# Splitting off the last expert of a 32-expert MoE layer, and moving one norm tile's statistics to ScalarE

**Trace summary.** One profiled execution on the slowest core, in us unless ns is written; L12 is line 12 of the kernel. 1 busy time (PEld: TensorE's weight loads), 2 busy tenths in 40 slices (PEclk: granted clock), 3 DMA queues, 4 the chain that ended last, 5 costly groups with the idle time before them and its releaser, 6 DMA issues.

```text
span 1202.1 us, 14771 instructions
## 1 busy us (share of the span) xinstructions
PE 1095.6 (91%) x6307; PEld 499.4 (42%) x6307; DVE 303.3 (25%) x558; ACT 156.9 (13%) x260; POOL 23.2 (2%) x30
## 2 busy tenths in 40 slices
PE   4999999988999999999999988899999889999885
PEld 1777887644333343333333333333333333333332
DVE  4167654392112111111111111111111111111113
ACT  1201323042001011100110011001100110010001
POOL 0000400010000000000000000000000000000000
PEclk9999999988999999999999999999999999999998
DMA  9988739557999999999999999999999999999993
GB/s 371 347 299 314 268 114 379 220 226 306 380 430 426 427 429 427 427 429 429 429 429 429 428 428 428 430 428 429 429 429 427 429 428 430 427 429 429 430 427 152
DMA packets 55110, 461.86 MB, mean 384 GB/s; under 512 B 6558, under 2 KB 8222, under 8 KB 29354
## 3 DMA queue, kind: packets, MB, share of 16 engines
q1 hardware_dynamic: 50816, 458.24, 91.7%
q10 hardware_dynamic: 4266, 3.21, 0.9%
HBM read 460.39 MB, written 1.05 MB: 384 GB/s over the span
## 4 chain that ended last, share of the span: by engine, by line
DMA 48%; PE 48%; DVE 2%; ACT 1%; SPq 0%; issue 0%; DVEq 0%
DMA ring<-w_up 24%; PE bank L1255 23%; DMA ring<-w_gate 22%; PE bank L1091 9%; PE bank L1281 3%; PE bank L1240 3%; PE bank L1187 2%; DMA ring<-w_in 2%; PE bank L1173 2%; PE bank L1083 2%; PE bank L1275 1%; PE bank L1125 1%; PE bank L1141 1%; PE bank L1070 0%; PE bank L1262 0%; PE bank L1099 0%
## 5 line engine op out<-in xcount | busy, mean ns | idle before, releaser
L1255 PE MATMUL bank<-ring,feat_region 128*64 128x512 f32 x3040 | 676.8, 596 | 68.0 <-DMA ring<-w_up 44.2
L1255 PEld LDWEIGHTS bank<-ring,feat_region 128*64 128x64 f32 x3040 | 208.5, 137 | 511.1 <-issue 388.0
L1091 PE MATMUL bank<-feat_region,ring 128*128 128x256 f32 x512 | 115.1, 384 | 2.5 <-DMA ring<-w_in 2.5
L1091 PEld LDWEIGHTS bank<-feat_region,ring 128*128 128x128 f32 x512 | 98.0, 192 | 21.0 <-issue 5.3
L924 DVE TENSOR_TENSOR gate_region<-bank,row_region 128x512 f32<-128x512 f32 x32 | 22.1, 692 | 313.2 <-PE bank L1255 313.2
L907 DVE TENSOR_SCALAR gate_region<-bank 128x512 f32<-128x512 f32 x32 | 22.1, 692 | 235.9 <-PE bank L1262 235.9
L642 ACT ACTIVATE ln_tok<-bank 128x256 f32<-128x256 f32 x32 | 12.3, 385 | 515.0 <-PE bank L1247 515.0
L919 DVE TENSOR_SCALAR acc_region<-bank 128x512 f32<-128x512 f32 x32 | 22.1, 692 | 209.5 <-PE bank L1262 209.5
L1281 PE MATMUL bank<-gate_region,ln_tok 64*128 64x512 f32 x264 | 65.6, 615 | 0.8 <-DVE gate_region L924 0.8
L1240 PEld LDWEIGHTS bank<-row_region,gate_region 128*128 128x128 bf16 x1584 | 56.3, 118 | 20.4 <-issue 20.1
L1240 PE MATMUL bank<-row_region,gate_region 128*128 128x64 bf16 x1584 | 59.9, 199 | 0.0
(11 more groups left out here) (185 smaller groups left out, 501.7 us busy)
## 6 DMA issues: line engine op xcount, KB each, us to landing
ring<-w_gate SPq DMA_DIRECT2D x64, 2048.0 KB, 32.1
ring<-w_down SPq DMA_DIRECT2D x64, 2048.0 KB, 35.4
ring<-w_up SPq DMA_DIRECT2D x62, 2048.0 KB, 35.2
ring<-w_in SPq DMA_DIRECT2D x9, 2048.0 KB, 11.7
ring<-w_ada SPq DMA_DIRECT2D x8, 2048.0 KB, 13.6
ring<-w_ada SPq DMA_DIRECT2D x8, 1024.0 KB, 15.6
ring<-w_o SPq DMA_DIRECT2D x2, 2048.0 KB, 10.2
ring<-w_pool_out SPq DMA_DIRECT2D x1, 2048.0 KB, 9.7
```

Source lines behind the costliest of these rows:

```text
L1091: last = nc.tensor.matmul(dst[:, q * S:(q + 1) * S], w[:, k, f * P:(f + 1) * P], u_t[:, k, :], start=k == 0, stop=k == KT - 1)
L1255: last = nc.tensor.matmul(dst[hf * CAP:(hf + 1) * CAP, :], lhs(k0 + k), tiles[k][:, hf * HALF:(hf + 1) * HALF], start=first and k == 0, st ...
```

**Timings so far.**

| what | value |
|---|---|
| time, median of 3 runs | 1205.24 us (1203.68 to 1205.49) |
| profiled execution: its time / its span | 1203.96 us / 1202.1 us |
| PE (TensorE matmul) busy | 91% |
| DVE (VectorE) / ACT (ScalarE) busy | 25% / 13% |
| granted TensorE clock, mean | 0.99 |
| share of the chain that ended last: DMA / PE / DVE / ACT | 48% / 48% / 2% / 1% |
| rate of the loads by 40ths of the span | 371 and 347 GB/s in the first two, 426 to 430 from the thirteenth on |
| idle time of PE before the expert streams (L1255) | 68.0 us, of which 44.2 us ended by a landing of w_up |

**Reference program.**

```python
def clamped_swiglu_expert(xb, wg, bg, wu, bu, wd, bd):
    g = xb @ wg + bg
    up = xb @ wu + bu
    g = jnp.minimum(g, SWIGLU_LIMIT)
    up = jnp.clip(up, -SWIGLU_LIMIT, SWIGLU_LIMIT)
    h = g * jax.nn.sigmoid(SWIGLU_ALPHA * g) * (up + 1.0)
    return h @ wd + bd
...
        u2 = layer_norm(x) * (1.0 + scale2) + shift2
        ffn = moe_ffn(u2, w_router[l], b_router[l], w_gate[l], b_gate[l], w_up[l], b_up[l],
                      w_down[l], b_down[l])
        x = layer_norm(DN_ALPHA * x + (1.0 + gate2) * ffn, ln2_g[l], ln2_b[l])
```

**Modification.** The last of the 32 experts is written out behind the loop, whose last three experts are written out too. Its six units are loaded in 2, 2, 2, 4, 2 and 4 pieces, each with a semaphore of its own. TensorE gathers no tokens for an expert behind it. The bias of the up projection is added between the two up units. The clamp and product that give `h` are done in two halves of 256 columns, as are the combine of the expert before, the transposes of `h` and ScalarE's copies of them; the second half of the transposes goes to bank 7. The final combine of TensorE stands ahead of its branch. For the final norm, ScalarE computes sum and sum of squares of the second tile from banks 2 and 3, now one PSUM tensor; VectorE keeps the statistics of the first. Parts of the diff left out here: new semaphores, and inside the branch the saving of the result banks and their return.

```diff
+PIECES = (2, 2, 2, 4, 2, 4)
...
+        total, neg_mean, squares = small[:, 24:25], small[:, 25:26], small[:, 26:27]
...
-        bank = [ctx.enter_context(nc.psum_tensor(f"bank{b}", [P, HALF], F32)) for b in range(8)]
+        bank2_3 = ctx.enter_context(nc.psum_tensor("bank2_3", [P, 2 * HALF], F32))
+        bank = [bank2_3[:, (b - 2) * HALF:(b - 1) * HALF] if b in (2, 3) else
+                ctx.enter_context(nc.psum_tensor(f"bank{b}", [P, HALF], F32)) for b in range(8)]
...
+        last_h_banks = (G_BANK[:, 0:S], M_BANK[:, 0:S])
...
-            with sp.Fori(1, TURNS) as i:
+
+            def load_unit(i, n):
+                sp.wait_ge(pe_unit_used, i * (BODY * UNITS) + (n - SLOTS + 1))
+                sp.dma_start(expert_view(n - EXTRA), expert_source(i * BODY + n // UNITS, n % UNITS)) \
+                  .then_inc(slot_landed[RING[(n - EXTRA) % SLOTS]], 16)
+
+            with sp.Fori(1, TURNS - 1) as i:
                 for n in range(BODY * UNITS):
-                    sp.wait_ge(pe_unit_used, i * (BODY * UNITS) + (n - SLOTS + 1))
-                    sp.dma_start(expert_view(n - EXTRA), expert_source(i * BODY + n // UNITS, n % UNITS)) \
-                      .then_inc(slot_landed[RING[(n - EXTRA) % SLOTS]], 16)
+                    load_unit(i, n)
+            for n in range((BODY - 1) * UNITS):
+                load_unit(TURNS - 1, n)
+            for k in range(UNITS):
+                n = (BODY - 1) * UNITS + k
+                sp.wait_ge(pe_unit_used, (TURNS - 1) * (BODY * UNITS) + (n - SLOTS + 1))
+                for q in range(PIECES[k]):
+                    rows = slice(q * (4 // PIECES[k]), (q + 1) * (4 // PIECES[k]))
+                    sp.dma_start(expert_view(n - EXTRA)[:, rows, :], expert_source(NE - 1, k)[:, rows, :]) \
+                      .then_inc(piece_landed[k][q], 16)
...
-            with act.Fori(0, TURNS) as i:
-                for j in range(BODY):
+            def expert_copies(i, experts):
+                for j in range(experts):
...
+            with act.Fori(0, TURNS - 1) as i:
+                expert_copies(i, BODY)
+            expert_copies(TURNS - 1, BODY - 1)
+            act.wait_ge(scatter_t_done, NE)
+            nc.scalar.activation(scatter_t[:, (NE - 1) % 2], M_BANK[:, 0:S].rearrange("p (t n) -> p t n", t=NT),
+                                 ACT.Copy).then_inc(scatter_t_ready, 1)
+            act.wait_ge(gate_min_ready, NE)
+            nc.scalar.activation(sig, gate_min, ACT.Sigmoid, scale=SWIGLU_ALPHA).then_inc(sig_ready, 1)
+            for q in range(2):
+                act.wait_ge(last_h_t_done, q + 1)
+                nc.scalar.activation(h_t[:, 2 * q:2 * q + 2, :],
+                                     last_h_banks[q].rearrange("p (c n) -> p c n", c=2), ACT.Copy) \
+                  .then_inc(last_h_t_ready, 1)
...
-            for t in range(NT):
-                act.wait_ge(final_moments, t + 1)
-                nc.scalar.activation(std[:, t:t + 1], moments[:, t, 1:2], ACT.Sqrt, bias=eps).then_inc(final_std, 1)
+                act.wait_ge(ovf_pe, 6 * CHUNKS * NE + 2)
+            n_final = [0]
+
+            def final(ins):
+                n_final[0] += 1
+                ins.then_inc(act_final, 1)
+                act.wait_ge(act_final, n_final[0])
+
+            act.wait_ge(combined, 2 * NT)
+            final(nc.scalar.activation(feat_region[:, 0:D], bank2_3[:, :], ACT.Copy, accum_out=total))
+            final(nc.scalar.activation(neg_mean, total, ACT.Identity, scale=-1.0 / D))
+            act.wait_ge(final_moments, 1)
+            nc.scalar.activation(std[:, 0:1], moments[:, 0, 1:2], ACT.Sqrt, bias=eps).then_inc(final_std, 1)
+            final(nc.scalar.activation(feat_region[:, 0:D], bank2_3[:, :], ACT.Square, bias=neg_mean,
+                                       accum_out=squares))
+            nc.scalar.activation(std[:, 1:2], squares, ACT.Sqrt, scale=1.0 / D, bias=eps).then_inc(final_std, 1)
...
-            with dve.Fori(0, TURNS) as i:
-                for j in range(BODY):
+            def expert_steps(i, experts):
+                for j in range(experts):
...
+            with dve.Fori(0, TURNS - 1) as i:
+                expert_steps(i, BODY)
+            expert_steps(TURNS - 1, BODY - 1)
+
+            def column_pairs(tile, q):
+                return tile.rearrange("p (a k) -> p a k", k=4)[:, :, 2 * q:2 * q + 2]
+
+            dve.wait_ge(gate_done, NE)
+            nc.vector.tensor_scalar(gate_min, G_BANK[:, :], SWIGLU_LIMIT, None, ALU.min).then_inc(gate_min_ready, 1)
+            dve.wait_ge(sig_ready, NE)
+            nc.vector.tensor_tensor(sig, sig, gate_min, ALU.mult).then_inc(last_chain, 1)
+            dve.wait_ge(last_chain, 1)
+            dve.wait_ge(pe_unit_used, NE * UNITS - 2)
+            for q in range(2):
+                nc.vector.tensor_scalar(column_pairs(up_c, q), column_pairs(U_BANK[:, :], q),
+                                        SWIGLU_LIMIT, -SWIGLU_LIMIT, ALU.min, ALU.max).then_inc(last_chain, 1)
+                dve.wait_ge(last_chain, q + 2)
+                nc.vector.scalar_tensor_tensor(out=column_pairs(h, q), in0=column_pairs(up_c, q), scalar=1.0,
+                                               in1=column_pairs(sig, q), op0=ALU.add, op1=ALU.mult) \
+                  .then_inc(last_h_ready, 1)
+            dve.wait_ge(pe_unit_used, NE * UNITS)
+            nc.vector.tensor_tensor(y, Y_BANK[:, :], gate2_halves, ALU.mult).then_inc(y_ready, 1)
...
             dve.wait_ge(ld_ln2, 32)
+            for hf in range(2):
+                dve.wait_ge(combined, hf + 1)
+                final(nc.vector.bn_stats(stats[:, 0, hf, :], bank[hf][:, :]))
+            nc.vector.bn_aggr(moments[:, 0, :], stats[:, 0]).then_inc(final_moments, 1)
+            dve.wait_ge(final_moments, 1)
             for t in range(NT):
-                for hf in range(2):
-                    dve.wait_ge(combined, 2 * t + hf + 1)
-                    final(nc.vector.bn_stats(stats[:, t, hf, :], bank[2 * t + hf][:, :]))
-                nc.vector.bn_aggr(moments[:, t, :], stats[:, t]).then_inc(final_moments, 1)
-                dve.wait_ge(final_moments, t + 1)
+                if t == 1:
+                    dve.wait_ge(final_std, 2)
                 for hf in range(2):
                     cols = slice(hf * HALF, (hf + 1) * HALF)
                     final(nc.vector.scalar_tensor_tensor(out=x_tok[:, t, cols], in0=bank[2 * t + hf][:, :],
-                                                         scalar=moments[:, t, 0:1], in1=ln_rows[:, 0, cols],
-                                                         op0=ALU.subtract, op1=ALU.mult))
+                                                         scalar=moments[:, 0, 0:1] if t == 0 else neg_mean,
+                                                         in1=ln_rows[:, 0, cols],
+                                                         op0=ALU.subtract if t == 0 else ALU.add, op1=ALU.mult))
                 dve.wait_ge(final_std, t + 1)
                 final(nc.vector.reciprocal(rstd[:, t:t + 1], std[:, t:t + 1]))
...
-            with pe.Fori(1, TURNS) as i:
+            with pe.Fori(1, TURNS - 1) as i:
                 turn(i, False)
+            turn(TURNS - 1, False, BODY - 1)
+
+            def last_stream(dst, lhs, k, first, last_one):
+                tiles = ring_tiles((BODY - 1) * UNITS + k - EXTRA)
+                for kt in range(4):
+                    if kt % (4 // PIECES[k]) == 0:
+                        pe.wait_ge(piece_landed[k][kt // (4 // PIECES[k])], 16)
+                    if k == 4 and kt % 2 == 0:
+                        pe.wait_ge(last_h_t_ready, kt // 2 + 1)
+                    for hf in range(2):
+                        last = nc.tensor.matmul(dst[hf * CAP:(hf + 1) * CAP, :], lhs(4 * (k % 2) + kt),
+                                                tiles[kt][:, hf * HALF:(hf + 1) * HALF],
+                                                start=first and kt == 0, stop=last_one and kt == 3)
+                last.then_inc(pe_unit_used, 1)
+                return last
+
+            def last_gathered(kt):
+                return x_sel[:, kt, :]
+
+            b = (NE - 1) % 2
+            pe.wait_ge(x_sel_ready, NE)
+            for k in range(2):
+                last_stream(G_BANK, last_gathered, k, k == 0, False)
+            add_bias(G_BANK, b, 0).then_inc(gate_done, 1)
+            pe.wait_ge(scatter_ready, NE)
+            transpose_scatter().then_inc(scatter_t_done, 1)
+            last_stream(U_BANK, last_gathered, 2, True, False)
+            add_bias(U_BANK, b, 1, False)
+            last_stream(U_BANK, last_gathered, 3, False, True)
+            pe.wait_ge(scatter_t_ready, NE)
+            pe.wait_ge(y_ready, NE)
+            for q in range(2):
+                combine(q, 1 - b, y, False)
+                pe.wait_ge(last_h_ready, q + 1)
+                for kt in (2 * q, 2 * q + 1):
```

(46 more changed lines are left out.)

**Effect.** The kernel needs nearly the same time, 0.24% less.

| kernel | time, median | ratio to the kernel before, 95% interval |
|---|---|---|
| before | 1204.96 us (1203.49 to 1206.74, 20 runs) | |
| changed | 1201.72 us (1200.22 to 1203.85, 20 runs) | 0.9976 (0.9970 to 0.9982) |

The change makes the kernel 3.2 us, or 0.24%, faster, where 5.6 us were forecast. The profiled executions have spans of 1202.1 and 1199.9 us.

A forecast was written before the change was run, and what follows sets the result against it. Loads bound the kernel through the expert loop, then TensorE alone behind the last w_up landing. 1205.24 - 4.4 (pieces and gather) - 1.2 (norm) = 1199.6 us, range 1197.6 to 1202.2.

The forecast's parts named there:

- What bounds the end: Behind the last w_up landing TensorE alone sets the pace; w_down loads barely allow down streams ending near 1183.2 us.
- Pieces and gather: Behind the last w_up landing: quarter-unit streaming gains 2.7 us, dropping the gather 1.7 us; 4.4 us in all.
- the landing was taken to stay at 1172.34 us: End of the expert loop: the last w_up unit lands at 1172.34 us, the fixed point for the 4.4 us gain.
- The norm: Final norm: 1.65 us of statistics leave VectorE's queue, first tile delayed by a few tenths; net gain 1.2 us.
- TensorE's branch: At the end: the branch already hides behind the last product on VectorE, so its move gives nothing.
- A second reload of ScalarE's table: Final norm, rival: ScalarE reloads its table more than once, costing 2.6 us more; no chance of its own given.
- The forecast of a slower kernel: Last expert's loads: pieces carried at 350 GB/s, last landing 6 us later, about 1206 us; slower given 0.03.

**Why the prediction was right in direction and range, and high on the gain.**

**Main cause.** The kernel is 3.24 us faster (1204.96 to 1201.72 us) because TensorE has 3.98 us less to do between the last landing of w_up and the start of the down streams (8.17 to 4.19 us), and because the end from the down streams on is 1.11 us shorter (14.54 to 13.43 us). Against this, the last landing of w_up comes 2.00 us later. The forecast was a gain of 5.6 us, to 1199.6 us with a range up to 1202.2. By the traces the gain is 3.09 us, and the missing 2.5 us are these 2.00 us, 0.42 us in the hand-over to the down streams and 0.09 us behind the down streams. The time lies in the range because the range was wide, not because the delay of the landing was foreseen.

**What bounds the end.** The prediction said that behind the last w_up landing TensorE alone sets the pace, and that the loads of w_down allow it, but barely. Both held: the chain runs through TensorE from that landing to the last product on VectorE, and the last quarter of w_down landed 0.2 us before TensorE's first matmul on it.

**Pieces and gather.** Expected: 2.7 us from streaming only a quarter unit behind the landing, and 1.7 us from the gather left out, 4.4 us in all. On TensorE's side 3.98 us arrived. The last quarter took 1.08 us instead of 0.9, and combine and transposes in halves 3.07 us where the forecast left them 2.87 (8.17 - 4.4 - 0.9). With whole units again in the changed kernel, the down streams started 6.77 us instead of 4.19 us after the landing, and the kernel took 1203.79 us.

**The step that failed: the landing was taken to stay at 1172.34 us.** The prediction counted the written-out code as free and the pieces as carried at full rate; its sum moved everything behind the landing and nothing ahead of it. To compare executions, the landing is measured here from an event that all kernels share, ScalarE's copy of the scatter of expert 28, some 94 us ahead of it. The larger part of the 2.00 us is code. With nothing changed in the kernel before but TensorE's last turn written out, four loads of 16 KB of instructions appeared between 1080 and 1176 us, and the last w_up landing came 1.42 us later against that event (94.98 instead of 93.56 us). With the changed kernel's loop on TensorE shifted so that experts 28 to 30 run from it, the four loads were gone, the landing came 1.54 us earlier and the kernel took 1200.16 instead of 1201.72 us. The rest is the pieces. From the landing of the last whole unit to that of the last w_up piece the kernel before takes 19.58 us, the changed kernel 20.01 and the kernel with the shifted loop 20.03. In the DMA records of the changed kernel an 8 KB transfer takes 313 ns at the median and a 4 KB one 161, where a 16 KB one takes 613. An engine has eight 16 KB transfers for each 2 MB unit; cut into halves for three units (13 ns more each) and into quarters for the fourth (31 ns more each), that is 3 x 8 x 13 + 8 x 31 = 560 ns, an estimate from these records, somewhat above the 0.44 us measured.

The Trainium skill's rule that instruction loads are mostly hidden ("Runtime: NRT & Kernel Launch", "Instruction fetch mechanics") holds here for TensorE, whose idle times ahead of matmuls in this stretch end on landings of weights; it does not hold for the weights, whose landing moved by 1.42 us. Why a load on one engine moves a whole unit, the Trainium skill says in "DMA: Bandwidth & Descriptors", "Why a DMA increments its semaphore by 16 and not by 1": a DMA runs on up to 16 engines that finish independently, and its semaphore is full only with the last. The traces agree. Behind each of the four instruction loads one of the 16 steps of a unit's semaphore falls back by 1.5 to 1.6 us, each time another one, and the other 15 keep their spacing. So the four loads fell on four different engines and cost each about 1.55 us, the load of 1.02 to 1.08 us and a weight transfer right behind it that takes 1.10 to 1.15 us instead of 0.613. That is why the landing moved by 1.3 to 1.6 us in the traces with such loads, and not by four times 1.55.

**The norm.** Expected: a net gain of 1.2 us, with ScalarE's second square root done about when VectorE needs it and the first tile held back by a few tenths. Measured: 1.09 us for ScalarE's part (14.52 us from the down streams to the end with the norm put back as before, 13.43 us with it changed), the second root 0.2 us ahead of VectorE, the first tile held back by 0.64 us. With the norm put back, the kernel took 1202.65 us, 0.93 us more.

**TensorE's branch.** Expected: its move gives nothing, as it hides behind the last product on VectorE. That held: in the kernel before too, the combine starts 0.05 us after that product. What the prediction did not have is a pair of small effects around it that cancel. VectorE started its statistics 0.42 us after the first half of the combine before and 0.04 us after it in the changed kernel with the norm put back; the last output write then comes 13.41 us after the down streams instead of 13.77. And from the last output write to the end the kernels that load the last expert in pieces take 1.11 to 1.12 us, those that load it in whole units 0.74 to 0.76. What causes either is not shown; the second goes with the pieces, as the changed kernel with whole units does not have it.

**The rivals.** A second reload of ScalarE's table did not occur: there is one load of 1.28 us on the path. The forecast of a slower kernel assumed that the pieces would drop to 350 GB/s. They ran at 422 in the stretch where it would have shown, so this way to 1206 us had the right place, the landing, and a far too large size. Its 6 us were also more than its own rates give: the four units up to that landing, 8.4 MB, take 4.5 us longer at 350 than at 430 GB/s.

**What to carry to other kernels.**

- Where every DMA engine is saturated by weights, straight code delays landings: each of the four loads of 16 KB of TensorE instructions, for four written-out experts, cost one engine about 1.55 us, and together they moved the last landing by 1.4 us. Put the odd iterations at the front of a loop or into it, not into the stretch whose last landing sets the end.
- Cut only the last loads into pieces, and count all sides: here 0.4 to 0.5 us for the smaller transfers and 0.36 us at the very end, against 2.6 us less work behind the last landing.
- Two totals that agree can hide two changes that cancel. Split the end at an event inside it, such as the last output write, before calling a step worth nothing.
- When a change removes work behind a landing, check first that the landing itself stays where it was; measure it from an event that both kernels share, as single executions here differ by up to 2.8 us in front of it (1078.78 to 1081.53 us).

**What the runs showed of the hardware.**

- TensorE's loop of four experts ran from about 480 to 1180 us without one instruction load, in the kernel before and in the one with the shifted loop. With its last turn of four experts written out, four loads of 16 KB came, of 1.02 to 1.08 us each, while a weight transfer of the same 16 KB takes 0.613 us.
- The 16 steps in which a whole unit raises its semaphore keep their spacing within 0.02 us for 100 us of loads (1074 to 1177 us, kernel before). An instruction load shows as one step that falls back by 1.5 to 1.6 us and stays back.
- The loads showed no idle time: the DMA share was 1.00 to 1.01 in the stretches with the delay and 1.01 without. They hardly show in the mean rate either: with TensorE's last turn written out it was 427 GB/s from 1080 to 1130 and from 1130 to 1176 us, against 429 and 428 before. Spread over 16 engines, four times 1.55 us would be 0.4 us (an estimate from these figures); the landing, which waits for the slowest engine, moved by 1.42 us.
- SyncE's issues moved onto the chain of waits in the kernels with pieces: issues of w_up pieces took up to 4.51 us, and the last quarter of w_up was issued 22.7 us ahead of its landing instead of 35.4. The DMA engines stayed fully busy all the same, and the landing in the kernel with the shifted loop leaves at most 0.46 us for it and the smaller transfers together.
